# Attention values: numerator and denominator from one full-width matmul per head

## The edit

For each chunk of keys the values are kept in 192 columns: head 0's 64, 64 of ones, head 1's 64. Columns 0 to 127 give head 0's numerator on partitions 0 to 63 of bank 4 and its denominator on 64 to 127; columns 64 to 191 give head 1's denominator on partitions 0 to 63 of bank 5 and its numerator on 64 to 127. The four tiles `va` lie behind the first 4096 bytes of the four weight slots; VectorE fills in the ones at the head of each attention layer. ScalarE writes the values by two strided copies in place of one copy. VectorE empties the two banks by four copies of 64 partitions, and in the last block by two copies and two products that read PSUM.

```diff
--- before.py
+++ after.py
@@ -468,7 +468,7 @@
         self.wp = self.sb("wp", e0 + 6 * WMAX * 4, 2048, BF16)
 
         self.kT = self.sb("kT", a0, S, BF16)
-        self.vT = self.sb("vT", a0 + 4096, S, BF16)
+        self.va = [self.sb("va", woff + k * SLOTB + 4096, 768, BF16) for k in range(4)]
         self.qT = self.sb("qT", a0 + 8192, 4 * S, BF16)
         self.ct = self.sb("cos", a0 + 24576, 512, F32)
         self.sgq = self.sb("sinq", a0 + 26624, 512, F32)
@@ -1050,20 +1050,17 @@
 
             qt, j, kc = steps[i]
             pe.wait_ge(self.act_done, ("P", li, i + 1))
-            if kc == 0:
-                self.take([4, 5], ("pv", li, qt, j))
+            if i == 0:
+                pe.wait_ge(self.vec_done, ("vones", li))
             if i in (0, 4, 8, 12):
                 pe.wait_ge(self.act_done, ("vT", li, i // 4))
-            for k in (kc, kc + 1):
-                pt = self.P[(i + k - kc) % PN]
-                for g in range(2):
-                    pe.mm(self.bank(4, 512, g * 64, g * 64 + 64), self.vT[:, k * 128 + g * 64:k * 128 + g * 64 + 64],
-                          pt[:, g * 512:g * 512 + 512], k == 0, k == 15)
-            for k in (kc, kc + 1):
-                pt = self.P[(i + k - kc) % PN]
-                for g in range(2):
-                    ins = pe.mm(self.bank(5, 512, g * 64, g * 64 + 64), self.ones[:, 0:64],
-                                pt[:, g * 512:g * 512 + 512], k == 0, k == 15)
+            for g in range(2):
+                if kc == 0:
+                    self.take([4 + g], ("pv", li, qt, j, g))
+                for k in (kc, kc + 1):
+                    pt = self.P[(i + k - kc) % PN]
+                    o = (k % 4) * 192 + g * 64
+                    ins = pe.mm(self.bank(4 + g), self.va[k // 4][:, o:o + 128], pt[:, g * 512:g * 512 + 512], k == 0, k == 15)
             ins.then_inc(self.mm_done.h, self.mm_done.mark(("PV", li, i), ("PV", li, i + 1)))
             if kc == 14:
                 self.ev_note(("pv", qt, j))
@@ -1456,7 +1453,11 @@
             bk = self.bank(self.banks(full)[0])
             act.wait_ge(self.mm_done, full)
             tt = key[1]
-            ins = act.act(self.vT[:, tt * 512:tt * 512 + 512], bk, AF.Copy)
+            act.wait_ge(self.vec_done, ("vones", li))
+            va = self.va[tt][:, :].rearrange("p (t c) -> p t c", t=4)
+            bk = bk.rearrange("p (t c) -> p t c", t=4)
+            for g in range(2):
+                ins = act.act(va[:, :, g * 128:g * 128 + 64], bk[:, :, g * 64:g * 64 + 64], AF.Copy)
             ins.then_inc(self.act_done.h, self.act_done.mark(("vT", li, tt), *self.freed(full)))
         elif kind in ("s1", "s2"):
             bk = self.bank(self.banks(full)[0])
@@ -1900,8 +1901,19 @@
             return tt
         return 4 + tt - TABLES[li][0]
 
+    def vec_ones(self, li):
+
+        dve = self.dv
+        if li:
+            dve.wait_ge(self.mm_done, ("dn", li - 1, 2, 7, 1))
+        for k in range(4):
+            va = self.va[k][:, :].rearrange("p (t c) -> p t c", t=4)
+            ins = dve.memset(va[:, :, 64:128], 1.0)
+        self.vdid(ins, ("vones", li))
+
     def vec_lead(self, li):
         self.nroot = 0
+        self.vec_ones(li)
         for i, it in enumerate(LEAD_ITEMS[li]):
             self.now = LEAD[li] + i
             if li == 2 and it == ("v", 2):
@@ -1981,8 +1993,15 @@
             else:
                 n = qt * 4 + j - 1
                 dve.wait_ge(self.vec_done, ("att", li, n // 4, n % 4))
-            self.vdid(dve.copy(self.den[:, :], self.bank(5)), ("den", li, qt, j))
-            self.vdid(dve.copy(self.num[:, :], self.bank(4)), ("num", li, qt, j), *self.freed(("pv", li, qt, j)))
+            last = (qt, j) == (3, 3)
+            self.vdid(dve.copy(self.den[0:64, :], self.bank(4, 512, 64, 128)), ("den", li, qt, j, 0))
+            if not last:
+                self.vdid(dve.copy(self.num[0:64, :], self.bank(4, 512, 0, 64)), ("num", li, qt, j, 0),
+                          *self.freed(("pv", li, qt, j, 0)))
+            self.vdid(dve.copy(self.den[64:128, :], self.bank(5, 512, 0, 64)), ("den", li, qt, j, 1))
+            if not last:
+                self.vdid(dve.copy(self.num[64:128, :], self.bank(5, 512, 64, 128)), ("num", li, qt, j, 1),
+                          *self.freed(("pv", li, qt, j, 1)))
             self.side.add(self.vec_quotient(li, qt, j, self.now))
         elif kind == "o":
             tt, d = key[1], key[2]
@@ -2010,13 +2029,20 @@
         last = (qt, j) == (3, 3)
         for k in range(4):
             yield from self.side.until(at + (0 if last else 1 + k))
-            dve.wait_ge(self.vec_done, ("den", li, qt, j))
+            dve.wait_ge(self.vec_done, ("den", li, qt, j, 1))
             a = self.den[:, k * 128:k * 128 + 128]
             self.vdid(dve.recip(a, a), ("rden", li, qt, j, k))
         yield from self.side.until(at + (0 if last else 5))
         dve.wait_ge(self.vec_done, ("rden", li, qt, j, 3))
         o = j * S + qt * 512
-        self.vdid(dve.two(self.qT[:, o:o + 512], self.num[:, :], self.den[:, :], ALU.mult), ("att", li, qt, j))
+        if not last:
+            dve.wait_ge(self.vec_done, ("num", li, qt, j, 1))
+            self.vdid(dve.two(self.qT[:, o:o + 512], self.num[:, :], self.den[:, :], ALU.mult), ("att", li, qt, j))
+            return
+        self.vdid(dve.two(self.qT[0:64, o:o + 512], self.bank(4, 512, 0, 64), self.den[0:64, :], ALU.mult),
+                  *self.freed(("pv", li, qt, j, 0)))
+        self.vdid(dve.two(self.qT[64:128, o:o + 512], self.bank(5, 512, 64, 128), self.den[64:128, :], ALU.mult),
+                  ("att", li, qt, j), *self.freed(("pv", li, qt, j, 1)))
 
     def vec_s1(self, li, tt, at, step):
         dve = self.dv
```

## The program it belongs to

```python
DEPTH = 4   # layers 0 and 2 have attention, 1 and 3 a pooling mixer; each layer ends with a gated MLP
# SEQ 2048, D_MODEL 1024, head dim 64, 8 query heads, 2 key/value heads

def gqa_block_attention(q, k, v):
    ...
    def one_block(q_blk):  # (B,Q_BLOCK,Hkv,G,D)
        s = jnp.einsum('bqhgd,bkhd->bhgqk', q_blk, k, preferred_element_type=jnp.float32) * scale
        p = jax.nn.softmax(s, axis=-1).astype(v.dtype)
        return jnp.einsum('bhgqk,bkhd->bqhgd', p, v)
    ...

def attn_shortconv_mixer(h, w_in, q_g, k_g, conv_w, w_out, tables):
    ...
    attn_out = gqa_block_attention(q, k, v)                    # (B,S,512)
    conv_out = gate_b * dwconv3(gate_c * conv_in, conv_w)       # (B,S,512)
    return jnp.concatenate([attn_out, conv_out], axis=-1) @ w_out
```

## Baseline

| | |
|---|---|
| time, median of 3 | 3037.4 us (3037.31 to 3040.17) |
| profiled execution | 3038.27 us, span of its slowest core 3036.7 us |
| PE, DVE, ACT, POOL busy | 93%, 63%, 56%, 44% of the span |
| chain that ended last | PE 68%, DVE 18%, ACT 6% |
| attention loops | about 95 to 490 us (layer 0), 1610 to 1977 us (layer 2) |
| `pt` by values, matmuls | 1024, 161.1 us busy |
| `pt` by ones, matmuls | 1024, 154.7 us busy |
| granted TensorE clock, 400 to 480 us | 1.00 |

### Profiler output for the unedited kernel

The page is one execution under the profiler, slowest core; times in us unless marked ns, Lnnn a source line. Parts: engine busy times, 40 slices in busy tenths (PEclk is TensorE's granted clock), DMA queues, the critical chain, the costliest instruction groups (busy, mean ns, idle before and its releaser), DMA issues.

```text
span 3036.7 us, 43962 instructions; the slowest of 8 cores (3023.8 to 3036.7 us)
## 1 busy us (share of the span) xinstructions
PE 2829.7 (93%) x18422; PEld 1601.1 (53%) x18520; DVE 1915.2 (63%) x2431; ACT 1692.0 (56%) x2209; POOL 1323.2 (44%) x1184
## 2 busy tenths in 40 slices
PE   4899988999999999999978999889999999999988
PEld 1333323666665665666632333356666666566655
DVE  3556665838678584837464575677484867867372
ACT  3677765536555555535446777835455555554343
POOL 4302364617455362525251124574372744545242
PEclk8999999999999999999989999999999999999999
DMA  6211323666556564666612022257574655668686
GB/s 162 46 19 32 63 36 62 106 110 113 98 98 112 89 115 80 107 113 105 114 35 49 12 52 49 43 83 119 101 118 81 115 94 98 113 106 142 105 135 102
DMA packets 74742, 268.12 MB, mean 88 GB/s; under 512 B 7984, under 2 KB 9136, under 8 KB 74544
## 3 DMA queue, kind: packets, MB, share of 16 engines
q0 software_dynamic: 61632, 241.20, 47.8%
q1 hardware_dynamic: 12912, 24.10, 2.9%
HBM read 498.05 MB, written 8.39 MB: 167 GB/s over the span
## 4 chain that ended last, share of the span: by engine, by line
PE 68%; DVE 18%; ACT 6%; POOL 2%; DMA 2%; issue 2%; another core or an unknown queue 0%; SPq 0%; DVEq 0%; ACTq 0%; POOLq 0%
PE ps L253 68%; DVE tmp L267 8%; DVE hT L267 3%; DVE at L267 2%; ACT pt L259 1%; ACT tmp L258 1%; DMA w<-w_up 1%; POOL at L263 1%; ACT L259 1%; DMA sink<-sinT 1%; POOL xT L263 1%; ACT ps L259 1%; DVE den L287 1%; DVE ev L267 1%; ACT ps L258 1%
## 5 line engine op out<-in xcount | busy, mean ns | idle before, releaser
L253 PE MATMUL ps<-hT,w 128*128 128x342 bf16 (+6 forms) x9488 | 1527.4, 318 | 56.7 <-DMA w<-w_up 19.4
L253 PEld LDWEIGHTS ps<-hT,w 128*128 128x128 bf16 x9536 | 916.3, 98 | 636.0 <-issue 63.3
L267 DVE SCALAR_TENSOR_TENSOR tmp<-ps,prm,tmp 128x682 f32<-128x682 f32 (+4 forms) x1056 | 968.4, 927 | 381.9 <-ACT tmp L258 361.9
L258 ACT ACTIVATE tmp<-ps,prm 128x682 f32<-128x682 f32 (+4 forms) x528 | 436.3, 829 | 613.8 <-PE ps L253 612.9
L253 PE MATMUL ps<-act,w 128*128 128x340 bf16 (+7 forms) x4046 | 623.3, 310 | 19.4 <-DVE act L267 14.9
L259 ACT ACTIVATE pt<-ps,cst 128x1024 bf16<-128x1024 f32 x512 | 538.9, 1111 | 171.9 <-PE ps L253 171.8
L253 PEld LDWEIGHTS ps<-act,w 128*128 128x128 bf16 x4048 | 394.9, 98 | 222.3 <-DVE act L267 16.9
L263 POOL TENSOR_TENSOR act<-tmp,tmp 128x682 bf16<-128x682 f32 (+4 forms) x252 | 413.5, 1641 | 172.0 <-ACT tmp L258 170.6
L299 POOL DMA_DIRECT2D w<-w_up x264 | 152.4, 577 | 445.3 <-PE ps L253 403.8
L258 ACT ACTIVATE sqa<-ps 128x340 bf16<-128x340 f32 (+5 forms) x176 | 79.9, 454 | 351.8 <-PE ps L253 351.6
L258 ACT ACTIVATE tmp<-tmp 128x682 f32<-128x682 f32 (+4 forms) x264 | 201.8, 765 | 27.6 <-DVE tmp L267 27.3
(11 more groups left out here) (122 smaller groups left out, 2320.4 us busy)
## 6 DMA issues: line engine op xcount, KB each, us to landing
w<-w_up POOLq DMA_DIRECT2D x264, 512.0 KB, 5.3
w<-w_dn POOLq DMA_DIRECT2D x92, 704.0 KB, 7.2
w<-w_out POOLq DMA_DIRECT2D x32, 512.0 KB, 5.3
w<-w_in POOLq DMA_DIRECT2D x22, 512.0 KB, 6.9
xT<-xT SPq DMA_DIRECT2D x3, 2048.0 KB, 9.9
cos<-cosT SPq DMA_DIRECT2D x13, 256.0 KB, 3.1
wp<-w_pool POOLq DMA_DIRECT2D x6, 512.0 KB, 5.0
wlate<-w_dn POOLq DMA_DIRECT2D x4, 704.0 KB, 18.7
```

The costliest lines, as they stand in the source:

```text
L253: return self.ride(self.e.matmul(out, lhsT, rhs, start=start, stop=stop), last)
L258: return self.ride(self.e.activation(out=out, in_=in_, func=func, scale=scale), last)
L267: return self.ride(self.e.scalar_tensor_tensor(out=out, in0=in0, scalar=scalar, in1=in1, op0=op0, op1=op1), last)
```

## A guess before measuring

The prediction took TensorE to set the pace in the attention loops: -28 us off its stream, +3, +4 and +2 given back, sum -19, giving 3018 us, 8 times in 10 between 3004 and 3033 us.

## Measured

Run time went up by 0.73%.

| | before | after |
|---|---|---|
| executions compared | four, 3037.31 to 3040.17 us, median 3037.4 | two, 3058.30 and 3060.41 us |
| ratio after / before | | 1.0073, 95% interval 1.0056 to 1.0090 |
| span of the slowest core, profiled execution | 3036.7 us | 3058.8 us |
| mean granted TensorE clock, medians of the two dies | 0.979, 0.979 | 0.972, 0.970 |
| DVE busy | 1915.2 us | 1960.9 us |

What follows compares the result with a forecast made beforehand.

Steps and rivals of the forecast that it cites:

- TensorE as the bound of the attention loops: Attention loops: exponentials wait 83.8 us for TensorE's scores in 400 us, value matmuls 0.6 us for exponentials; less TensorE time shortens the loop.
- 28 us off its stream: Value matmuls: four full-width ones replace eight half-width, saving some 0.11 us per two chunks at 256 places in two layers.
- 3 us where ScalarE is near its limit: Late in each attention loop ScalarE is close to being the limit, which gives back 3 us.
- 4 us of waits for the freed banks: Block ends: four copies instead of two free bank 5 1.2 us later; TensorE's new waits put at 4 us.
- 2 us at the layer's head and end: New waits at a layer's head, split copies of the values and the last block's second product: 2 us given back.
- A copy of half the partitions costs as much as a whole one: VectorE at block ends: a copy costs 0.61 us, expected the same with half the partitions; bank 5 comes free 1.2 us later.
- the other evictions: VectorE at block ends: other evictions queue behind bank 5's later release; no separate size given.
- Scores and fills do cover most of the release of the banks: Block ends: scores and fills cover the copies; before, TensorE waited for `num` only 2.9 us in sixteen blocks.
- The strongest way to the other side: Nothing covers the two added copies; 32 block ends each stall TensorE 1.2 us: 38 us back, 3052 us; slower by over 0.2%: 0.10.

## Afterwards

### Why the prediction was wrong

The prediction took TensorE as the bound of the attention loops, 28 us off its stream through matmuls of one shape, and 9 us given back: 3 us where ScalarE is near its limit, 4 us of waits for the freed banks, 2 us at the layer's head and end.

**The main cause.** The change puts four copies of 64 partitions where two of 128 stood, at each of 32 block ends, ahead of everything else in VectorE's order. TensorE then waits for what stands behind them, and its clock falls after many of these waits. With the new matmuls and only two whole copies, which leaves out the sorting of the two heads' halves, the kernel took 3014 us, 21 us less than the kernel before on the same chip (3035.1). With the four copies it takes 3059 us, and 3061 in another measurement, 22 and 23 us more than the kernel before measured beside it. So the two added copies cost about 43 us. With the old matmuls and four half copies the kernel took 3067 us: 32 us for the copies alone.

**TensorE as the bound, and the gain of the matmuls: right.** Eight half-width matmuls took 0.99 us and four full-width ones take 0.87 us up to the fills, at 256 places. With two whole copies the change was worth 21 us, where the forecast's terms without the copies give 23 (28 less 3 and 2). On core 1, where nearly all matmul records are there, TensorE's busy time in the loops fell by 24 us in that kernel, at a clock of 0.99 and 0.99 instead of 0.99 and 1.00, so the 28 us off its stream were at most a little over-sized.

**The 3 us for ScalarE near its limit and the 2 us at the layer's head and end: not seen.** With the new matmuls and two whole copies TensorE waited 9.4 us for the exponentials in both loops on core 4, where it had waited 9.5, and the first loop began no later (118.1 us against 119.6). What was given back instead was 2.5 us more of idle time on core 1 and the slightly lower clock; that this comes near the 5 us put down is in part luck.

**A copy of half the partitions costs as much as a whole one: nearly right.** The prediction took 0.61 us per copy. Each of the four takes 0.71 to 0.73 us from its start to the next one's, where the half that is read or written changes every time, and the next copy is held back as well: it starts 2.88 us after the first instead of 1.20, so 1.7 us late rather than 1.2. The Trainium skill, page "VectorE: DVE Perf Modes", section "Two Vector instructions with no wait between them", says that a Vector instruction is held until the earlier ones have finished if its input or its output begins in another group of 32 partitions than the last one in that memory did. By that rule each of the changed kernel's copies is held, and with the old matmuls and four half copies only those that change the half; the traces agree, with 0.71 to 0.73 us for the former, and 0.61 us (same half) against 0.70 to 0.72 us (other half) in the latter.

**The step that failed: who pays for the added copies.** The prediction priced only TensorE's waits for the two banks, at 4 us; they grew by 4.6 us (from 4.0 to 8.6 us in both loops on core 4), so that term was right. It named the other evictions (VectorE's copies out of PSUM) that queue behind the block's copies, but gave them no price. They cost more: the waits for the squares of a projected q rose from 3.4 to 13.6 us and those for the gated product `convT` from 2.9 to 12.4 us. The copy of a projected q comes right behind the block's copies, ScalarE squares it, and TensorE's next matmul sums the squares. Scores and fills do cover most of the release of the banks, as the prediction said, but that matmul stands in front of the fills. All waits of TensorE in the loops went from 43.5 to 68.2 us; with two whole copies they were 41.6.

**The clock was not in the sum at all.** Behind an idle time of 2.7 us the granted clock was at its lower level of 1.2 GHz for a while: four value matmuls took 1.91 us instead of 1.04. At the five waits for squares of 2.5 to 2.7 us in a core's loops the clock fell 66 times of 80 over all cores of two executions, late in the wait or just behind it, and not the other 14 times. Over both loops about 22 us of full speed went to a lower clock (0.96 and 0.97 where it was 0.99 and 1.00), nearly as much as the waits grew. That idleness is the reason, and not the new stream, is shown twice. With the new matmuls and two whole copies the clock was 0.99 in both loops. And a kernel did useless work in the idle time: with 80 score matmuls repeated at those five places it took 3052.5 to 3055.7 us against 3059.5 and 3062.0, the clock fell at none of them, and the same value matmuls took 1.03 us again. These five places carry some 6 us; the other falls follow waits for `convT`, for the banks and for other evictions, which no run filled. The Trainium skill, page "Advanced Engine Details and Errata", section "Clock Domains", states that TensorE's array clock is gated to 1.2 GHz when idle. The trace agrees on the level; in time the clock read 1.00 through the idle time that ended at 224.36 us, and 0.50 from about 1.2 us behind it.

**The strongest way to the other side** was, in the prediction, that nothing covers the copies, so that each block end stalls for 1.2 us: 3052 us with a chance of 0.10 for slower. The direction came true by another path: most block ends do not stall for the banks (nine waits on core 4, 8.6 us together), but at five of them TensorE waits 2.5 to 2.7 us for the squares, others hold back `convT`, and the lower clock nearly doubles the price.

**Moving the copies helps in part.** With bank 5's two copies behind VectorE's other work of the same step the kernel took 3043 to 3045 us in five of six executions: the waits for the squares fell to 1.1 us each, and those for the banks rose from 8.6 to 24.8 us in the two loops, with the clock still at 0.97. That takes back some 13 of the 43 us that the two added copies cost; the rest stayed with four copies, moved to other waits.

The two added copies cost 43 us with the new matmuls and 32 us with the old ones. The windows of core 4 split this (one execution each). With the new matmuls the loops grow by 45 us, 27 of TensorE's idle time and 18 of its busy time, which is mostly the lower clock; with the old ones by 31 us, 22 and 9. Both parts go with the longer delay of the next copy, 1.7 us against 1.4: the long waits for squares are 2.49 to 2.71 us against 2.15 to 2.37, and at the latter the clock fell 18 times of 38. What stays open is why it falls at one wait and not at another of the same length.

### What to carry to other kernels

An engine that is busy 63% of the time can still be the one on which the bound engine waits: ask for each added instruction what stands behind it in its engine's order, and who waits for that, not only what it frees itself. Where the bound engine is TensorE, price a new wait with the clock that it may cost; here a 2.7 us idle time mostly cost 1.7 us more (5.6 us at a mean clock of 0.70 behind it). Before a layout is chosen for the matmul's sake, count how many instructions empty its banks, since half the partitions cost as much as all of them.

### What the runs showed of the hardware

- A VectorE copy of 64 partitions by 512 took 0.69 us, as one of 128 partitions did. From start to start it was 0.61 us after a copy of the same partitions, and 0.70 to 0.73 us where the half read or written changed.
- TensorE's clock fell at 66 of 80 waits for the same operand of 2.49 to 2.71 us, at 18 of 38 of 2.15 to 2.37 us, and at none of those up to 1.14 us.
- Useless matmuls made the kernel faster: 80 of them, some 1.7 us at each of five places, took it from about 3061 to 3055 us.
- Half-width matmuls, two side by side, cost little more than full-width ones: eight took 0.99 us and four full-width ones 0.87 us, counted to the fills behind them.
